# Expert weights as 2 MB items with 16,384 contiguous bytes per partition

## The edit

The weights of the experts are laid out ahead of the launch. An item is 2 MB: for each partition 16,384 contiguous bytes, four rows of w_gate or w_up or two of w_down, each row 128 after the one before it. The twelve slots become six pairs, filled, awaited and released as one, so that `moe_used` counts 12 per expert rather than 24; the first fill of a pair waits for both of its slots. Gate and up matmuls of an item now cover four quadrants with four rows, and the gathers are woven in two at a time. The model dimension is no longer permuted (`ffn_dims`, the norm weights, the router). The last w_down stays in 1 MB items of the same columns, and these have 8,192 contiguous bytes per partition from an array of their own. The waits of VectorE and ScalarE on `moe_used` follow the new counts, and SyncE counts up `down_begun` once per expert; the diff below leaves those out.

```diff
-    return slice(256 * (k // 2) + k % 2, 256 * (k // 2) + 256, 2)
+    return slice(P * k, P * k + P)
...
-    moe_slots = [4, 5, 6, 7] + sorted(range(4), key=lambda i: free_at[i]) + [8, 9, 10, 11]
-    RING = len(moe_slots)
+    moe_pairs = [2, 3] + sorted(range(2), key=lambda d: max(free_at[2 * d], free_at[2 * d + 1])) + [4, 5]
+    RING = len(moe_pairs)
...
+    def pair_buf(d):
+        both = ring[:, 2 * d:2 * d + 2, :] if d < 4 else (ring_b if d == 4 else ring_c)[:, :, :]
+        return both.rearrange("p s c -> p (s c)")
...
-    wg_v = w_gate[0].rearrange("e (j p k) f -> e j p k f", p=P, k=2)
-    wu_v = w_up[0].rearrange("e (j p k) f -> e j p k f", p=P, k=2)
-    wd_v = w_down[0].rearrange("e (r p) n -> e r p n", p=P)
-    wd_last = w_down[0, E - 1].rearrange("(r k p) (j n) -> j r p k n", p=P, k=2, n=1024)
...
         def expert_item(e, i):
 
-            s = moe_slots[i % RING]
-            what, j = i // 8, i % 8
-            dst = slot_buf(s).rearrange("p (k c) -> p k c", k=2)
-            if what == 2:
-                sp.dma_start(slot_buf(s), wd_v[bass.ds(e, 1), j].rearrange("a p n -> (a p) n")).then_inc(ring_full[s], 16)
-            else:
-                src = (wg_v, wu_v)[what][bass.ds(e, 1), j]
-                sp.dma_start(dst, src.rearrange("a p k f -> (a p) k f")).then_inc(ring_full[s], 16)
+            d = moe_pairs[i % RING]
+            src = (w_gate, w_up, w_down)[i // 4][bass.ds(e, 1), i % 4]
+            sp.dma_start(pair_buf(d), src.rearrange("a p n -> (a p) n")).then_inc(ring_full[2 * d], 16)
 
         def last_down_item(j):
 
-            s = moe_slots[(16 + j) % RING]
-            dst = slot_buf(s).rearrange("p (k c) -> p k c", k=2)
-            sp.dma_start(dst, wd_last[j // 4, j % 4]).then_inc(ring_full[s], 16)
+            s = 2 * moe_pairs[(8 + j // 2) % RING] + j % 2
+            sp.dma_start(slot_buf(s), w_down_last[j]).then_inc(ring_full[s], 16)
 
 
         for i in range(RING):
-            s = moe_slots[i]
+            d = moe_pairs[i]
             if i == 0:
                 sp.wait_ge(ret_out, 8)
                 sp.wait_ge(ret_gated, 2)
-            if s < 4:
-                _, b0, q0 = items[max(n for n in range(n_items) if slot[n] == s)]
-                sp.wait_ge(lo_split, place(b0, 4 * q0 + 3) + 1)
-            if s == 8:
+            if d < 2:
+                for s in (2 * d, 2 * d + 1):
+                    _, b0, q0 = items[max(n for n in range(n_items) if slot[n] == s)]
+                    sp.wait_ge(lo_split, place(b0, 4 * q0 + 3) + 1)
+            if d == 4:
                 sp.wait_ge(chunk_used, CHUNKS * (NB + NO))
-            if s == 10:
+            if d == 5:
                 sp.wait_ge(r_pe, 1)
             expert_item(0, i)
         with sp.Fori(0, E - 1) as e:
-            for i in range(RING, RING + 24):
-
-                if i == 15:
-                    sp.wait_ge(moe_used, e * 24 + (i - RING + 2))
-                elif i != 16:
-                    sp.wait_ge(moe_used, e * 24 + (i - RING + 1))
-                expert_item(e + 1 if i >= 24 else e, i % 24)
-        for i in range(RING, 24):
-            sp.wait_ge(moe_used, 24 * (E - 1) + i - RING + 1)
-            if i < 16:
-                expert_item(E - 1, i)
-            else:
-                last_down_item(i - 16)
+            for i in range(RING, RING + 12):
+                sp.wait_ge(moe_used, e * 12 + (i - RING + 1))
+                if i == 8:
+                    sp.sem_inc(down_begun, 1)
+                expert_item(e + 1 if i >= 12 else e, i % 12)
+        for i in range(RING, 8):
+            sp.wait_ge(moe_used, 12 * (E - 1) + i - RING + 1)
+            expert_item(E - 1, i)
+        for j in range(8):
+            if j % 2 == 0:
+                sp.wait_ge(moe_used, 12 * (E - 1) + 8 + j // 2 - RING + 1)
+            last_down_item(j)
...
-            for j in range(8):
-                s = moe_slots[(16 + j) % RING]
-                pe.wait_ge(ring_full[s], g * (16 * 8) + (fills[s] + 16 * (2 * ei + 2)))
-                for cb in range(4):
-                    quad = (j + cb) % 4
-                    last = mm(bank[cb][32 * quad:32 * quad + 32, :], hT[:, j, :], slot_buf(s)[:, 512 * cb:512 * cb + 512],
-                              start=j < 4, stop=j >= 4)
+            for j in range(4):
+                d = moe_pairs[(8 + j) % RING]
+                pe.wait_ge(ring_full[2 * d], g * (16 * 8) + (fills[2 * d] + 16 * (2 * ei + 2)))
+                w = pair_buf(d).rearrange("p (k c) -> p k c", k=2)
+                for r in (2 * j, 2 * j + 1):
+                    for cb in range(4):
+                        quad = (r + cb) % 4
+                        last = mm(bank[cb][32 * quad:32 * quad + 32, :], hT[:, r, :], w[:, r % 2, 512 * cb:512 * cb + 512],
+                                  start=r < 4, stop=r >= 4)
                 last.then_inc(moe_used, 1)
...
-                s = moe_slots[(16 + j) % RING]
-                pe.wait_ge(ring_full[s], g * (16 * 8) + (fills[s] + 16 * (2 * ei + 2)))
+                s = 2 * moe_pairs[(8 + j // 2) % RING] + j % 2
+                pe.wait_ge(ring_full[s], 16 * 8 * g + fills[s] + 16 * (2 * ei + 2) if j % 2 == 0 else fills[s] + 16)
...
-                for j in range(8):
-                    if ei == 0 and m == 0 and j == 0:
-                        gather(g, 0)
-                        gather(g, 1)
+                for j in range(4):
                     if ei == 0 and m == 0:
-
-                        pe.wait_ge(xg_dve, g * 8 + (j + 1))
-                    i = 8 * m + j
-                    s = moe_slots[i % RING]
-                    pe.wait_ge(ring_full[s], g * (16 * 8) + (fills[s] + 16 * (2 * ei + i // RING + 1)))
-                    w = slot_buf(s).rearrange("p (k c) -> p k c", k=2)
+                        if j == 0:
+                            gather(g, 0)
+                            gather(g, 1)
+                        for n in (2 * j, 2 * j + 1):
+                            pe.wait_ge(xg_dve, g * 8 + (n + 1))
+                            if n < 6:
+                                gather(g, n + 2)
+                    i = 4 * m + j
+                    d = moe_pairs[i % RING]
+                    pe.wait_ge(ring_full[2 * d], g * (16 * 8) + (fills[2 * d] + 16 * (2 * ei + i // RING + 1)))
+                    w = pair_buf(d).rearrange("p (k c) -> p k c", k=4)
                     for half in range(2):
-                        for kk in range(2):
-                            quad = 2 * ((j + half) % 2) + kk
-                            last = mm(bank[2 * m + half][32 * quad:32 * quad + 32, :],
-                                      xg[:, 2 * j + kk, CAP * ei:CAP * ei + CAP],
-                                      w[:, kk, 512 * half:512 * half + 512], start=j < 2, stop=j >= 6)
+                        for kk in range(4):
+                            last = mm(bank[2 * m + half][32 * kk:32 * kk + 32, :],
+                                      xg[:, 4 * j + kk, CAP * ei:CAP * ei + CAP],
+                                      w[:, kk, 512 * half:512 * half + 512], start=j == 0, stop=j == 3)
                     last.then_inc(moe_used, 1)
-                    if ei == 0 and m == 0 and j < 6:
-                        gather(g, j + 2)
...
+    def wide_items(w):
+
+        w = np.asarray(w)[0]
+        return w.reshape(E, 4, -1, P, w.shape[2]).transpose(0, 1, 3, 2, 4).reshape(E, 4, P, 4096)
...
-        "w_gate": inputs["w_gate"], "w_up": inputs["w_up"], "w_down": inputs["w_down"], "fw": inputs["final_norm_w"],
+        "w_gate": wide_items(inputs["w_gate"]), "w_up": wide_items(inputs["w_up"]), "w_down": wide_items(inputs["w_down"]),
+        "w_down_last": tiles(np.stack([last_down[256 * r:256 * r + 256, 1024 * j:1024 * j + 1024]
+                                       for j in range(2) for r in range(4)]), (8,)), "fw": inputs["final_norm_w"],
```

More of the change, by code:

```diff
@@ L168, in build @@
 def build(nc, x, x_cols, cond, w_mod_a, w_mod_b, b_row, w_in, rpb, w_out,
-          w_gate, w_up, w_down, fw, k_decay, k_small, k_late, out):
+          w_gate, w_up, w_down, w_down_last, fw, k_decay, k_small, k_late, out):
     es = ExitStack()
@@ L319, in build @@
     og_ok, og_pe, tg_ok = sem("og_ok"), sem("og_pe"), sem("tg_ok")
+    down_begun = sem("down_begun")
     moe_used, gathered, xg_dve = sem("moe_used"), sem("gathered"), sem("xg_dve")
@@ L1148, in _ @@
                 for m in range(2):
-                    act.wait_ge(moe_used, g * 96 + (24 * ei + 8 * m + 8))
+                    act.wait_ge(moe_used, g * 48 + (12 * ei + 4 * m + 4))
                     if m == 0:
@@ L1548, in down_rows @@
         def down_rows(g, ei):
-            dve.wait_ge(moe_used, g * 96 + (24 * ei + 24))
+            dve.wait_ge(moe_used, g * 48 + (12 * ei + 12))
             for cb in range(4):
@@ L1558, in down_columns @@
             for half in range(2):
-                dve.wait_ge(moe_used, g * 96 + (24 * ei + 4 * half + 20))
```

(13 more changed lines are left out.)

## What the kernel has to compute

```python
def expert_choice_ffn(h, w_router, w_gate, w_up, w_down):
    b, n, d = h.shape                                # 1, 256, 2048
    cap = CAPACITY_FACTOR * n // N_EXPERTS           # 32
    logits = jnp.einsum('bnd,de->ben', h, w_router).astype(jnp.float32)
    affinity = jax.nn.softmax(logits, axis=1)
    gates, idx = lax.top_k(affinity, cap)
    xe = jax.vmap(lambda hb, ib: hb[ib])(h, idx)
    hid = jax.nn.silu(jnp.einsum('becd,edf->becf', xe, w_gate)) * jnp.einsum('becd,edf->becf', xe, w_up)
    ye = jnp.einsum('becf,efd->becd', hid, w_down) * gates[..., None].astype(h.dtype)
    ...
```

## The kernel as it stood

| | before |
|---|---|
| median of 3 timed runs | 1732.27 us (1732.18 to 1732.37) |
| the profiled execution | 1733.4 us |
| its span | 1731.4 us, mean granted clock 0.884 |
| PE busy | 1469.4 us, 85% of the span |
| DVE / ACT / POOL busy | 718.3 / 340.2 / 100.6 us |
| HBM read | 589.69 MB, 342 GB/s over the span |
| chain that ended last | PE 54%, DMA 37%, DVE 4% |
| its largest lines | DMA ring_c<-in_w_down 20%, DMA ring<-in_w_up 14% |
| an item of w_gate, issue to landing | 25.4 us (median) |

### One profiled run, no edit

How to read it: one execution, slowest core, us unless ns; L and a number is a source line. 1 busy time by engine, 2 the same in 40 slices (tenths; PEclk the granted TensorE clock), 3 DMA queues, 4 the chain that set the end, 5 groups by cost and what they waited for, 6 DMA issues and landing times.

```text
span 1731.4 us, 19998 instructions
## 1 busy us (share of the span) xinstructions
PE 1469.4 (85%) x7776; PEld 837.8 (48%) x7776; DVE 718.3 (41%) x1153; ACT 340.2 (20%) x583; POOL 100.6 (6%) x82
## 2 busy tenths in 40 slices
PE   4999999999999999979778787776777786877776
PEld 2778788778887777754213241221332131332212
DVE  5446777677768777552012032201211220321123
ACT  3344333233433345440000000000000000000001
POOL 0000000014312240000000000000000000000001
PEclk9999999999999999988787687788887877887887
DMA  9995658657646745579999999999999999999995
GB/s 398 419 390 202 243 195 302 233 194 258 228 171 242 292 173 202 203 283 409 421 421 421 422 420 421 421 421 421 421 421 421 422 421 421 421 421 422 420 421 240
DMA packets 83059, 593.04 MB, mean 343 GB/s; under 512 B 9240, under 2 KB 9368, under 8 KB 12192
## 3 DMA queue, kind: packets, MB, share of 16 engines
q1 hardware_dynamic: 81664, 585.14, 83.8%
q10 hardware_dynamic: 1312, 6.68, 1.0%
HBM read 589.69 MB, written 2.10 MB: 342 GB/s over the span
## 4 chain that ended last, share of the span: by engine, by line
PE 54%; DMA 37%; DVE 4%; issue 2%; ACT 1%; SPq 1%; POOL 0%; DVEq 0%; POOLq 0%; ACTq 0%
DMA ring_c<-in_w_down 20%; DMA ring<-in_w_up 14%; PE bank L552 8%; PE bank L553 7%; PE bank L554 7%; PE bank L808 7%; PE bank L868 5%; PE bank L548 2%; PE bank L549 2%; PE bank L799 2%; PE bank L550 2%; PE bank L825 2%; DMA ring<-in_w_mod_a 2%; PE bank L504 1%; DMA ring_b<-in_w_down 1%
## 5 line engine op out<-in xcount | busy, mean ns | idle before, releaser
L868 PE MATMUL bank<-ring,xg 128*32 128x512 f32 x1536 | 226.6, 697 | 89.8 <-DMA ring<-in_w_up 51.5
L1258 DVE TENSOR_TENSOR whl<-ring,whl 128x512 fp32r<-128x512 f32 x276 | 209.2, 761 | 159.2 <-ACT whl L944 158.2
L944 ACT ACTIVATE whl<-ring 128x512 fp32r<-128x512 f32 x276 | 173.7, 630 | 295.9 <-PE bank L554 227.0
L552 PE MATMUL bank<-whl,uh 128*128 128x512 f32 x512 | 207.0, 404 | 5.2 <-DVE vv L1287 1.9
L554 PE MATMUL bank<-whl,ul 128*128 128x512 f32 x512 | 200.3, 391 | 0.0
L553 PE MATMUL bank<-whl,uh 128*128 128x512 f32 x512 | 200.3, 391 | 0.0
L1586 DVE COPY gup<-bank 128x512 f32<-128x512 f32 x32 | 22.1, 691 | 400.7 <-PE bank L868 400.7
L868 PEld LDWEIGHTS bank<-ring,xg 128*32 128x32 f32 x1536 | 38.6, 114 | 246.1 <-DMA ring<-in_w_up 126.0
L1241 DVE SCALAR_TENSOR_TENSOR part<-ring,csT,part 128x1024 f32<-128x1024 f32 x105 | 142.9, 1361 | 0.1
L1152 ACT ACTIVATE gup<-bank 128x512 f32<-128x512 f32 x32 | 18.7, 597 | 623.8 <-PE bank L868 623.8
L808 PE MATMUL bank<-yy,gcur 128*128 128x512 f32 x256 | 128.4, 658 | 13.0 <-DVE yy L1538 13.0
(11 more groups left out here) (232 smaller groups left out, 1540.5 us busy)
## 6 DMA issues: line engine op xcount, KB each, us to landing
ring<-in_w_gate SPq DMA_DIRECT2D x128, 1024.0 KB, 25.4
ring<-in_w_mod_b SPq DMA_DIRECT2D x64, 1024.0 KB, 5.3
ring<-in_w_up SPq DMA_DIRECT2D x64, 1024.0 KB, 21.4
ring<-in_w_down SPq DMA_DIRECT2D x64, 1024.0 KB, 26.7
ring<-in_w_in SPq DMA_DIRECT2D x53, 1024.0 KB, 4.8
ring_b<-in_w_up SPq DMA_DIRECT2D x32, 1024.0 KB, 26.5
ring_c<-in_w_up SPq DMA_DIRECT2D x32, 1024.0 KB, 27.4
ring_b<-in_w_down SPq DMA_DIRECT2D x32, 1024.0 KB, 27.8
```

What stands on the lines that cost most here:

```text
L552: mm(ps, hi[:, k, cols], wh, start=k == 0, stop=False)
L868: last = mm(bank[2 * m + half][32 * quad:32 * quad + 32, :], xg[:, 2 * j + kk, CAP * ei:CAP * ei + CAP], w[:, kk, 512 * half:512 * half + ...
L944: a(whl[:, cidx % (AHEAD + 1), 0, :], slot_buf(slot[n])[:, 512 * (k % 4):512 * (k % 4) + 512], ACT.Copy).then_inc(hi_split, 1)
L1258: v.tensor_tensor(whl[:, cidx % (AHEAD + 1), 1, :], slot_buf(slot[n])[:, 512 * (k % 4):512 * (k % 4) + 512], whl[:, cidx % (AHEAD + 1), 0, ...
```

## Measured

Change in run time: -0.69%.

| | before | after |
|---|---|---|
| median, first set | 1732.32 us (1732.18 to 1733.53, 4 runs) | 1721.59 us (1720.96 to 1722.11, 4 runs) |
| ratio, first set | 1 | 0.9931, 95% interval 0.992 to 0.9942 |
| median, second set on one chip | 1732.74 us (13 runs) | 1721.94 us (4 runs), ratio 0.9939, 0.9922 to 0.9955 |
| the profiled execution, its span | 1733.4 us, 1731.4 us | 1721.63 us, 1719.7 us |
| DMA packets of the SyncE queue | 81664 | 53568 |

The account below looks back on a forecast made before the run. The prediction took the stream of expert weights, with DMA engines full at 421 GB/s, to bound the kernel from 796 to 1,688 us. Its terms gave 1732.3 - 12 - 0.5 + 2 = about 1722 us, between 1716 and 1732.

Parts of the forecast that it names:

- The rate: Expert stream in mid-stage: 16 KB packets raise it from 421 to 427 GB/s, saving 12 us over 892 us.
- the price of a packet: DMA engines in the expert stream: about 8 ns go with each packet whatever its length.
- the coarser slots cost the stream nothing once it runs: Expert stream after its start: TensorE keeps far ahead of the stream, so slots released in pairs cost nothing.
- The rival with a ceiling of the memory: Expert stream: 421 GB/s is the memory's limit, 16 KB rows bring nothing, about 1738 us; chance of slower 0.07.
- The start: Ring refill after about 775 us: first release waits for twice the items and their gathers, about 2 us later.
- The tail: Kernel end: a fixed time after the last w_down landing, still with 1 MB items, does not move.
- The saving of the last w_down: Last 8 MB of the stream: rows go from 4 KB to 8 KB, 20.5 to 19.9 us, 0.5 us saved.
- The sum: Whole kernel: 1732.3 - 12 - 0.5 + 2 = about 1722 us.

## Looking back

### Why the prediction was right, and where a step was off

**The cause.** The kernel became faster because the expert stream, which bounds 900 of its 1,730 us, is made of packets that each cost about 9 ns beside their bytes, and the change halves them. This was shown: with everything of the change kept but each 16 KB row cut into two 8 KB packets, the stream fell from 428 to 421 GB/s and the time rose from 1721.9 to 1735.0 us, 2 us above the kernel before. With the two halves side by side in memory, but for a gap of 256 bytes, it was 1735.4 us (and 1721.9 us without the gap on the same chip). With four packets of 4 KB it was 409 GB/s and 1761.4 us. Two steps, 1,504 and 3,008 packets more per engine, cost 13.1 and 26.4 us: 8.7 and 8.8 ns a packet. The first step compares two chips; on one chip it is 13.4 us, 8.9 ns.

**The rate: right.** The prediction took the price of a packet from the one place of the old trace where rows were 4 KB long, the last w_down at 410 GB/s beside 421 elsewhere. That gave 8 ns a packet, 427 GB/s at 16 KB and 12 us saved (by its own numbers, 892 x (1 - 421/427), it is 12.5). Measured: 428 GB/s, and 13.1 us between packets of 8 and 16 KB with all else equal (13.4 us on one chip). The straight line holds over three lengths: per engine, 160 ns for 4 KB (409 GB/s), 311 ns for 8 KB (421) and 613 ns for 16 KB (428), that is 151 ns for each further 4 KB. That the coarser slots cost the stream nothing once it runs held too: 2 MB items with packets of 8 KB went at the 421 GB/s of 1 MB items. The Trainium skill (DMA: Bandwidth & Descriptors, Why small descriptors are slow) says that each packet carries a fixed overhead of about three cycles, and works out what it costs a descriptor of 256 bytes. The runs agree that there is a fixed cost; its size is taken from them, about 9 ns, and halving the packets of 8 KB was still worth 1.5%. The same page of the Trainium skill puts the ceiling of the 16 ports into SBUF at 435 GB/s (Where 436 GB/s comes from). 151 ns for 4 KB on 16 engines is 434 GB/s, so the runs agree.

**The rival with a ceiling of the memory: wrong.** It said that 421 GB/s were all that the memory gives, and 1738 us. The memory gave 428.

**The start: right in kind.** The prediction gave the coarser slots 2 us, as the first release needs twice the items. The first issue after the ring is full comes at 779.9 us rather than 777.5. But then the refill runs more evenly (before, it ran at 399 GB/s first and at 358 only from 784 us, where the prediction has 358 from the beginning; after, it runs at 415 there), so that by 790 us after is only 0.57 MB behind (180 x 2 + 399 x 4 + 358 x 6 = 4,104 KB against 262 x 4 + 415 x 6 = 3,538 KB), 1.3 us of the stream. In a second profile of the changed kernel the rate from 778 to 800 us was 335 GB/s against 379 before, 0.97 MB or 2.3 us behind. So the size held, and it differs from one execution to the next.

**The tail: this step failed.** The prediction said that a fixed tail follows the last landing of w_down and does not move, because the last items stay at 1 MB. It does move. What starts the tail is the last item of w_up: its sums, activations and hidden values keep TensorE, ScalarE and VectorE at work until w_down is there, but for a wait of 0.51 us before and for none after. The chain before named w_down because that wait ended last, by half a microsecond. That w_up item is now 2 MB, and its matmuls take 3.50 us behind its landing rather than 1.89, at much the same granted clock (0.54 of 2.4 GHz from 1,681 to 1,684.5 us after, 0.57 from 1,693.6 to 1,695.6 us before), near the lower level of 1.2 GHz. TensorE had idled for 3 us ahead of it, waiting for weights, where it was 0.56 us in the kernel before. The item ahead of it, as large, took 1.92 us at a clock of 1.00. In a second profile of the changed kernel the last item took 2.83 us after as long a wait, so the clock there differs between executions; what sets it is not shown. From the first of these matmuls to the end of the span it is 38.7 us where it was 37.8: the tail grew by 0.9 us, about the 1.6 us less the 0.5 us that are no longer waited (0.6 us in the second profile). The saving of the last w_down, 0.5 us by the prediction, does not reach the end any more, as nothing waits for it.

**The sum.** Predicted -12 - 0.5 + 2 = -10.5 us; measured -10.7 us. By the runs on one chip: -13.4 us for the packets and +2.6 us for all else (1735.4 us with two packets of 8 KB side by side, against 1732.7 us before); with the halves 1 MB apart, all else came to +2 us. In the profile of the changed kernel the start accounts for 1.3 us and the tail for 0.9 us. In the two profiles with packets of 8 KB it was 0.4 and 0.8 us in one, 1.8 and 3.3 us in the other (of an execution 2.9 us above its median), so how the 2 to 2.6 us divide stays open. The saving by the rate was put about 1 us too low and the growth of the tail was missed, by about as much; the two cancelled, and that the sum came within 0.2 us is luck.

### What to carry to other kernels

Where the DMA engines are full in the profile, look at how long the contiguous runs are: a run costs its bytes plus a fixed price per packet, and two stretches of one trace with different run lengths give that price before anything is built. Laying weights out ahead of the launch so that a partition's bytes form one run is worth more than making transfers larger, which alone brought nothing here. When items are made coarser, look at the last item in front of the final chain, and not only at the very last one: find it by asking what the engines do in the last forty microseconds, not by the last wait that the chain names. Here a small last item of w_up could give back about 1 us; this was not tried.

### What the runs showed of the hardware that was not expected

- A transfer to 64 neighbouring partitions, with rows of 16 KB, ran at 217 GB/s where the same bytes sent to 128 partitions ran at 428, with the engines at a share of 1.01 in both; the kernel took 2483 us. Busy engines say nothing of the rate here: a packet of 16 KB took about 1.2 us rather than 0.61. The Trainium skill (SBUF — State Buffer, The DMA port swizzle) says that bandwidth depends on how many of 16 ports the partitions reach, and that partitions 0 to 63 reach eight of them. The halving fits that; transfers of 1 MB to 128 partitions, in the kernel before, went at 421 GB/s. The rate rose to 278 GB/s late in the stage. In the trace's records of single packets, none of 16 KB took under 1.0 us from 800 to 1,000 us, and 304 of 1,693 took 0.6 to 0.7 us from 2,300 to 2,400 us. This would fit engines that drift apart, so that some are in one half while others are in the other; the records don't say which packet went where.
- SyncE's issue of a w_up item into the second buffer took 1,998 ns (median) with packets of 8 KB in 1 MB items and 333 ns with 16 KB in 2 MB. With 8 KB in 2 MB it took 373 ns, so the length of the packets isn't the cause, which stays open. It didn't limit the stream, whose engines were full in all three.
